# Layer 1 attention of a two-layer diffusion backbone: output products in high and low parts, and their order against the transposes

## The diff under test

The values are kept as a high fp32r part and the rest of it, a low part, side by side in one stationary block of 128 columns (v_att): the high part in the 64 columns whose result rows belong to the head, the low part in the other 64. ScalarE writes the high parts in four pieces, VectorE the low parts by four subtractions, ahead of the first maxima. Of the transposed probabilities ScalarE copies a high part to prT as before, and VectorE then writes a low part (prT_lo), the bank less the high part, in two subtractions for each head; bank 4 or 5 is free only after that. The outputs of a group are eight fp32r products: four with the high and four with the low probabilities, each with the block of 128 columns, so that the far rows hold what the low values give. ScalarE copies the far rows to SBUF (o_far), and VectorE adds them to the near rows while it writes o1. The scaling is shared: heads 0 and 1 of a group by VectorE, 2 and 3 by ScalarE. prT has one place for a group in place of two. On TensorE the outputs of G - 1 stand ahead of the transposes of G. VectorE's order for G is: scaling of two heads, the maxima of G + 1, the sum for the outputs of G - 1, the low probabilities of G. ScalarE's is: exponentials, scaling of two heads, the far rows of G - 1, the four copies.

```diff
--- before.py
+++ after.py
@@ -297,6 +297,10 @@
         mod_wh, mod_wl, MODQ = at_m, at_k, 16
         mod_in2, MODH = act_in, 16
         hT_v = rot_pe
+        at_hi, PROBS = o_pe, 1 + HEADS
+        at_far, FARS = ss_pe, 1 + HEADS
+        at_inv, INVS = y_done, 1 + HEADS
+        at_n2, NORMS = onorm, HEADS
         y_x, Y_X = x1T, 2 * KT
         ranked, paired, RANKED = hw_h, hw_l, [5 * HEADS, 5 * HEADS + 4 * NB]
         tabs, TABS = rms_p, [HEADS, HEADS + ND_MAX // GCH]
@@ -497,7 +501,8 @@
 
 
         A_KV = B_K
-        v1 = ar(A_KV, 1024, b=NB, c=256)
+        v_att = u_hi[:, :, :].rearrange("p a (c q h w d) -> p (a c) q h w d", c=2, q=2, h=2, w=2)
+        o_far = ar(A_OT + 2048, 512)
         qsum = ar(A_KV + 1024, 1024, s=2, t=512)
         A_C1 = A_LN + 4096
         c1 = ar(A_C1, C_ALL - C_KEEP)
@@ -505,7 +510,8 @@
         rawq = ar(A_C1 + 1024, 1024, s=2, t=512)
         rtmp = ar(A_OT + 2048, 1024, s=2, t=512)
         prb = ar(A_C1 + 1024, 2048, s=4, t=512)
-        prT = ar(A_HT, 4096, s=2, c=4, x=4, t=P)
+        prT = u_lo[:, :, :].rearrange("p a (c x t) -> p (a c) x t", c=2, x=4)
+        prT_lo = [v_parts[:, 3, :].rearrange("p (c x t) -> p c x t", c=2, x=4), p_parts[:, :, 0:512].rearrange("p c (x t) -> p c x t", x=4)]
 
 
         q_hi, q_lo = ([h_parts[:, part, 4 * half:4 * half + 4, :].rearrange("p k t -> p (k t)").rearrange("p (j t) -> p j t", j=8)
@@ -1370,7 +1376,11 @@
                 mm(bank[:, far], ident_r, mask_r[:, b, :], start=False, stop=True).then_inc(at_s, 1)
 
             def att_transposes(i):
-                pe.wait_ge(at_n, i + 1)
+                G, x = i // 4, i % 4
+                if x < 2:
+                    pe.wait_ge(at_n2, NORMS + 2 * G + x + 1)
+                else:
+                    pe.wait_ge(at_n, 2 * G + x - 1)
                 if i >= 2:
                     pe.wait_ge(at_tc, i - 1)
                 for c in range(4):
@@ -1381,14 +1391,19 @@
 
                 kv = ATT[G][0]
                 rows = slice((kv % 2) * SWA_D, (kv % 2 + 1) * SWA_D)
-                pe.wait_ge(at_tc, 4 * G + 4)
                 if G == 0:
                     pe.wait_ge(qk_sb, 11)
+                    pe.wait_ge(rope, 11)
                 if G >= 2:
                     pe.wait_ge(at_oc, G - 1)
-                for c in range(4):
-                    last = mm(banks[6 + G % 2][rows, :], v1[:, c, kv * SWA_D:(kv + 1) * SWA_D],
-                              prT[:, G % 2, c, :, :].rearrange("p x t -> p (x t)"), start=(c == 0), stop=(c == 3))
+                pe.wait_ge(at_hi, PROBS + 4 * G + 4)
+                for part in range(2):
+                    if part:
+                        pe.wait_ge(at_tc, 4 * G + 4)
+                    for c in range(4):
+                        probs = (prT_lo[c // 2][:, c % 2] if part else prT[:, c]).rearrange("p x t -> p (x t)")
+                        last = mm(banks[6 + G % 2][:, :], v_att[:, c, kv // 2, kv % 2].rearrange("p w d -> p (w d)"), probs,
+                                  start=(part == 0 and c == 0), stop=(part == 1 and c == 3))
                 last.then_inc(at_o, 1)
 
             for i in range(4):
@@ -1397,10 +1412,10 @@
                 if G < 7:
                     for x in range(4):
                         att_scores(4 * G + 4 + x)
+                if G:
+                    att_outputs(G - 1)
                 for x in range(4):
                     att_transposes(4 * G + x)
-                if G:
-                    att_outputs(G - 1)
             att_outputs(7)
             pe.wait_ge(at_oc, 8)
             mixer_out("wout1", o1, WOUT_ORDER[1])
@@ -1777,7 +1792,8 @@
                         modulate(1, k, 0, hT, 0, hT_done)
             act.wait_ge(qk_pe, 14)
             for i in range(2):
-                ins = af_(v1[:, 2 * i:2 * i + 2, :].rearrange("p b c -> p (b c)"), banks[4 + i][:, :], ACT.Copy)
+                for h in range(2):
+                    ins = af_(v_att[:, 2 * i:2 * i + 2, :, h, h, :], banks[4 + i][:, :].rearrange("p (c q h d) -> p c q h d", c=2, q=2, h=2)[:, :, :, h, :], ACT.Copy)
             ins.then_inc(qk_sb, 1)
 
             def exponentials(i):
@@ -1796,15 +1812,33 @@
 
             def probs_copy(i):
                 act.wait_ge(at_t, i + 1)
-                if i >= 8:
-                    act.wait_ge(at_o, (i - 8) // 4 + 1)
-                af_(prT[:, (i // 4) % 2, :, i % 4, :], banks[4 + i % 2][:, :].rearrange("p (c t) -> p c t", c=4), ACT.Copy).then_inc(at_tc, 1)
+                if i >= 4:
+                    act.wait_ge(at_o, i // 4)
+                af_(prT[:, :, i % 4, :], banks[4 + i % 2][:, :].rearrange("p (c t) -> p c t", c=4), ACT.Copy).then_inc(at_hi, 1)
+
+            def normalise(G):
+                st = stat[:, (G % 2) * 20:(G % 2) * 20 + 20]
+                act.wait_ge(at_inv, INVS + G + 1)
+                for x in range(2, 4):
+                    af_(prb[:, x, :], prb[:, x, :], ACT.Copy, scale=st[:, 12 + x:13 + x]).then_inc(at_n, 1)
+
+            def far_copy(G):
+                kv = ATT[G][0]
+                near, far = (slice(x * SWA_D, (x + 1) * SWA_D) for x in (kv % 2, 1 - kv % 2))
+                act.wait_ge(at_o, G + 1)
+                if G:
+                    act.wait_ge(at_oc, G)
+                af_(o_far[near, :], banks[6 + G % 2][far, :], ACT.Copy).then_inc(at_far, 1)
 
             for G in range(8):
                 for x in range(4):
                     exponentials(4 * G + x)
+                normalise(G)
+                if G:
+                    far_copy(G - 1)
                 for x in range(4):
                     probs_copy(4 * G + x)
+            far_copy(7)
             peer(1)
 
 
@@ -2615,16 +2649,36 @@
                 st = stat[:, (G % 2) * 20:(G % 2) * 20 + 20]
                 dve.wait_ge(at_k, MODQ + G + 1)
                 link(V.tensor_tensor(st[:, 12:16], st[:, 12:16], st[:, 16:20], ALU.add))
-                link(V.reciprocal(st[:, 12:16], st[:, 12:16]))
-                for x in range(4):
-                    V.tensor_scalar(prb[:, x, :], prb[:, x, :], st[:, 12 + x:13 + x], None, ALU.mult).then_inc(at_n, 1)
+                V.reciprocal(st[:, 12:16], st[:, 12:16]).then_inc(at_inv, 1)
+                dve.wait_ge(at_inv, INVS + G + 1)
+                for x in range(2):
+                    V.tensor_scalar(prb[:, x, :], prb[:, x, :], st[:, 12 + x:13 + x], None, ALU.mult).then_inc(at_n2, 1)
 
             def out_copy(G):
                 kv, b = ATT[G]
                 rows = slice((kv % 2) * SWA_D, (kv % 2 + 1) * SWA_D)
-                dve.wait_ge(at_o, G + 1)
-                V.tensor_copy(o1[rows, 4 * (kv // 2):4 * (kv // 2) + 4, b * P:(b + 1) * P],
-                              banks[6 + G % 2][rows, :].rearrange("p (x t) -> p x t", x=4)).then_inc(at_oc, 1)
+                dve.wait_ge(at_far, FARS + G + 1)
+                V.tensor_tensor(o1[rows, 4 * (kv // 2):4 * (kv // 2) + 4, b * P:(b + 1) * P],
+                                banks[6 + G % 2][rows, :].rearrange("p (x t) -> p x t", x=4),
+                                o_far[rows, :].rearrange("p (x t) -> p x t", x=4), ALU.add).then_inc(at_oc, 1)
+
+            def low_probs(G):
+                for i in range(4 * G, 4 * G + 4):
+                    dve.wait_ge(at_hi, PROBS + i + 1)
+                    if i >= 4:
+                        dve.wait_ge(at_o, G)
+                    for x in range(2):
+                        ins = V.tensor_tensor(prT_lo[x][:, :, i % 4, :], banks[4 + i % 2][:, 256 * x:256 * x + 256].rearrange("p (c t) -> p c t", c=2),
+                                              prT[:, 2 * x:2 * x + 2, i % 4, :], ALU.subtract)
+                    ins.then_inc(at_tc, 1)
+
+            dve.wait_ge(qk_sb, 11)
+            for i in range(2):
+                for h in range(2):
+                    ins = V.tensor_tensor(v_att[:, 2 * i:2 * i + 2, :, h, 1 - h, :],
+                                          banks[4 + i][:, :].rearrange("p (c q h d) -> p c q h d", c=2, q=2, h=2)[:, :, :, h, :],
+                                          v_att[:, 2 * i:2 * i + 2, :, h, h, :], ALU.subtract)
+            ins.then_inc(rope, 1)
 
             maxima(0)
             for G in range(8):
@@ -2633,6 +2687,7 @@
                     maxima(G + 1)
                 if G:
                     out_copy(G - 1)
+                low_probs(G)
             out_copy(7)
             ln2 = norms(2, 8, [2, 3], lambda b, half: banks[2 * (b - 2) + half][:, :], lambda b: 1, [[8 + 2 * half + i + 1 for half in range(2)] for i in range(2)])
             peer(1, ln2)
```

## The program it belongs to

```python
def attend(q, k, v, bias=None, sink=None):
    bsz, lq, hq, dh = q.shape
    hkv = k.shape[2]
    grp = hq // hkv
    s = jnp.einsum('bqhgd,bkhd->bhgqk', q.reshape(bsz, lq, hkv, grp, dh), k).astype(F32) * (dh ** -0.5)
    if bias is not None:
        s = s + bias
    ...
        sk = jnp.broadcast_to(sink.astype(F32).reshape(1, hkv, grp, 1, 1), s.shape[:-1] + (1,))
        p = jax.nn.softmax(jnp.concatenate([s, sk], axis=-1), axis=-1)[..., :-1]
    o = jnp.einsum('bhgqk,bkhd->bqhgd', p.astype(v.dtype), v)
    return o.reshape(bsz, lq, hq, dh)

def swa_mixer(hx, hc, w_in, sink, w_out, with_ctx):
    qx, kx, vx = qkv_heads(hx, w_in, SWA_Q_HEADS, SWA_KV_HEADS, SWA_HEAD_DIM)
    qc, kc, vc = qkv_heads(hc, w_in, SWA_Q_HEADS, SWA_KV_HEADS, SWA_HEAD_DIM)
    qx, kx = axial_rope(qx), axial_rope(kx)
    ...
        return attend(q, jnp.concatenate([k, kc], axis=1), jnp.concatenate([v, vc], axis=1), bias, sink)
    yx = unblock(lax.map(block, jnp.arange(s_len // Q_BLOCK))) @ w_out
```

## Baseline

| | us |
|---|---|
| median of 3 runs (lowest, highest) | 2720.21 (2717.95, 2722.85) |
| the profiled execution, its span | 2723.07, 2721.3 |
| granted TensorE clock, mean, as a share of full speed | 0.983 |
| busy over the span: PE, DVE, ACT | 2597.8, 2240.9, 1156.5 |
| start of the outputs' copy (L2626) in three following groups | 1871.40, 1880.69, 1889.97 |
| start of the mask product (L1370) of three following heads of a group | 1881.38, 1882.19, 1882.99 |
| the 32 maxima (L2606), busy together | 20.1 |
| the 8 copies of outputs (L2626), busy together, idle before them | 5.5, 25.7 |

### Its profile

How to read it: one execution, slowest core, us unless ns; L and a number is a source line. 1 busy time by engine, 2 the same in 40 slices (tenths; PEclk the granted TensorE clock), 3 DMA queues, 4 the chain that set the end, 5 groups by cost and what they waited for, 6 DMA issues and landing times. The chain is left out here.

```text
span 2721.3 us, 41668 instructions
## 1 busy us (share of the span) xinstructions
PE 2597.8 (95%) x14062; PEld 2251.0 (83%) x14062; DVE 2240.9 (82%) x4395; ACT 1156.5 (42%) x1914; POOL 851.5 (31%) x666
## 2 busy tenths in 40 slices
PE   7999999999989999999999999899999889999997
PEld 4888875899978999999999999775698668888886
DVE  5888885898877788888878888855488889999999
ACT  5333332333753333333333333325355546656664
POOL 0000001454852344443333333200387412211221
PEclk9999999999999999999999999999999999999999
DMA  6323233235799999998888889630345889999996
GB/s 275 124 78 131 82 134 117 78 132 164 218 332 366 340 333 337 338 340 317 308 308 308 310 310 316 235 117 1 139 148 180 319 334 355 355 339 350 352 355 233
DMA packets 240172, 674.01 MB, mean 248 GB/s; under 512 B 20204, under 2 KB 98644, under 8 KB 235860
## 3 DMA queue, kind: packets, MB, share of 16 engines
q1 hardware_dynamic: 184788, 471.61, 47.9%
q0 software_dynamic: 55296, 201.35, 20.7%
HBM read 631.15 MB, written 41.73 MB: 247 GB/s over the span
## 5 line engine op out<-in xcount | busy, mean ns | idle before, releaser
L1252 PE MATMUL bank<-v_parts,p_parts 128*128 128x512 f32 x3072 | 742.9, 392 | 7.7 <-DVE p_parts L2395 7.7
L1252 PEld LDWEIGHTS bank<-v_parts,p_parts 128*128 128x128 f32 x3072 | 577.5, 189 | 126.5 <-issue 7.4
L1187 PE MATMUL bank<-h_parts,u_hi 128*128 128x384 f32 (+1 forms) x2048 | 505.6, 330 | 1.7 <-DVE u_lo L2356 1.7
L1187 PEld LDWEIGHTS bank<-h_parts,u_hi 128*128 128x128 f32 x2048 | 367.0, 188 | 10.3 <-DVE u_lo L2356 2.3
L2393 DVE TENSOR_TENSOR v_parts<-arena,v_parts 128x1024 fp32r<-128x1024 f32 x256 | 313.9, 1226 | 44.6 <-ACT v_parts L1718 44.0
L1187 PE MATMUL bank<-h_parts,u_lo 128*128 128x384 f32 (+1 forms) x1024 | 337.7, 330 | 0.0
L1718 ACT ACTIVATE v_parts<-arena 128x1024 fp32r<-128x1024 f32 x256 | 269.1, 1051 | 68.9 <-PE bank L1252 51.6
L2724 POOL DMA_INDIRECT arena<-in_v,arena x128 | 196.4, 1534 | 321.5 <-DVE arena L2415 297.7
L1715 ACT ACTIVATE arena<-bank 128x384 f32<-128x384 f32 x104 | 50.9, 490 | 554.7 <-PE bank L1187 549.2
L2356 DVE TENSOR_TENSOR u_lo<-arena,u_hi 128x1024 fp32r<-128x1024 f32 x208 | 253.7, 1220 | 20.1 <-ACT u_hi L1639 18.5
L2724 POOL DMA_INDIRECT arena<-in_ug,arena x128 | 178.2, 1392 | 264.1 <-DVE arena L2408 238.0
(11 more groups left out here) (346 smaller groups left out, 4618.9 us busy)
## 6 DMA issues: line engine op xcount, KB each, us to landing
arena<-in_u SPq DMA_DIRECT2D x256, 512.0 KB
arena<-in_v SPq DMA_DIRECT2D x256, 512.0 KB
arena<-in_wm SPq DMA_DIRECT2D x80, 512.0 KB
gate_scratch<-arena SPq DMA_DIRECT2D x16, 2048.0 KB, 8.7
arena<-in_wst SPq DMA_DIRECT2D x15, 2048.0 KB, 8.1
arena<-gate_scratch SPq DMA_DIRECT2D x30, 768.0 KB
arena<-in_whd SPq DMA_DIRECT2D x8, 2560.0 KB, 9.3
arena<-in_wst SPq DMA_DIRECT2D x8, 1024.0 KB, 11.4
```

The lines of the kernel that those rows point to most:

```text
L1187: last = mm(banks[q][:, 0:ND[p]], w[:, q, col], h[:, k, DS[p]], start=(n3 == 0), stop=(n3 == 3 * KT - 1))
L1252: last = mm(banks[2 + 2 * b + half][:, :], x[:, q, at:at + P], y[:, q, col], start=(first and i == 0), stop=(final and i == 2))
```

## Measured

New time over old: 1.0059, so slower.

| | before | after |
|---|---|---|
| median, us (lowest, highest), 6 runs each | 2721.32 (2717.95, 2723.13) | 2738.16 (2733.17, 2742.53) |
| ratio of after to before | | 1.0059, 95% interval 1.0048 to 1.0071 |
| span of the profiled execution, us | 2721.3 | 2732.1 |
| granted TensorE clock, mean | 0.983 | 0.979 |
| end of the exponentials of group 0 to that of group 7 (seven groups), us | 62.3 | 80.1 |

The change makes the kernel slower by 0.59%; the medians lie 16.8 us apart. In the pair of traces the attention alone took 18.8 us more, up to the first product of the output projection. From there to the end the trace of after took 804.7 us and that of before 811.7.

A forecast was written before the change was run, and what follows sets the result against it. A ring through exponentials, VectorE's low parts and the last transposes and copy was to bound each group: 10.95 us against 9.3, 11.5 us over seven groups, plus about 1 us at the start, giving 2732 us, range 2723 to 2739.

The forecast's parts named there:

- one ring: Attention, exponentials of one group to the next: waiting for VectorE's low parts makes a group 10.95 us instead of 9.3.
- Scaling and maxima: VectorE work between a group's exponentials and the outputs' sum: 5.2 us less 0.8 for two scalings removed, so 4.4 us.
- the sum: VectorE's adding of far to near output rows, ahead of the low parts: 0.7 us per group.
- the low parts of two heads: VectorE's subtractions for heads 0 and 1, which must end before banks 4 and 5 are reused: 1.4 us.
- transposes, copy and signals: End of the group's chain: transposes of head 3 0.65 us, its copy by ScalarE 0.6, signals 0.2.
- Eight fp32r output products: TensorE's outputs of a group: 2.0 us in place of 3.65, at about 0.25 us per product.
- The group before: Attention group of the unchanged kernel, from one run of exponentials to the next: taken as 9.3 us.
- The forecast's own terms: Added time in the attention: 11.5 us over seven groups, and about 1 us for low values ahead of the first maxima.
- The rival: VectorE's low parts overlap better, TensorE alone sets the group: 1.65 us less each, kernel 2708 us; chance of faster 0.10.
- The 1 us for the low values ahead of the first maxima: Start of the attention: VectorE's low values ahead of the first maxima add about 1 us.
- The last group: Last attention group, before the output projection: shorter products and a longer chain of copies come out even.

## Afterwards

### Why the kernel got slower, and where the forecast was right and wrong

The forecast was 2732 us, slower by 0.45%, by one ring, the chain of work from the exponentials of one group to those of the next: each group would take 10.95 us in place of 9.3, since the transposes of the last two heads wait until VectorE has written the low probabilities of the first two. The kernel took 2738.16 us (ratio 1.0059, interval 1.0048 to 1.0071). Direction and main mechanism were right; one cost, the clock, was missing.

- **The main cause is the low probabilities on VectorE.** They hold the two banks of the transposes, and they stand behind the maxima and the outputs' sum. With them left out, and all 64 output products still run, five of seven groups took 9.2 us, the seven 66.7 us in place of 80.1 (62.3 before the change), and the kernel 2725.58 us, a ratio of 1.0010 in place of 1.0059. Of the 4.4 us that are left in the seven groups, 3.3 lie in the first three, which had been shorter before, and 1.5 in one with a stretch of half clock. At full clock, with the low probabilities in, a group took 10.4 to 10.7 us. It is their place in the ring that counts and not VectorE's load: VectorE was busy for 7.74 of 11 us around the full-clock group, and with the same work in another order, the outputs' sum behind the low probabilities, a full-clock group took 10.16 us in place of 10.68.

- **The ring's terms were right in size.** In the one group of the changed kernel that ran wholly at full clock, the timeline reads:

```profile
1905.23 0.17 DVE L2651 TENSOR_TENSOR small<-small 128x4 f32<-128x4 f32 x1 [2.01 <-ACT small L1811]
...
1905.64 0.88 DVE L2655 TENSOR_SCALAR arena<-arena,small 128x512 f32<-128x512 f32 x2
1906.44 2.48 DVE L2640 TENSOR_REDUCE small<-bank 128x1 f32<-128x512 f32 x4
...
1909.55 0.69 DVE L2661 TENSOR_TENSOR arena<-bank,arena 64x512 f32<-64x512 f32 x1
1910.28 0.42 DVE L2671 TENSOR_TENSOR v_parts<-bank,u_lo 128x256 fp32r<-128x256 f32 x1
1910.62 0.41 DVE L2671 TENSOR_TENSOR p_parts<-bank,u_lo 128x256 fp32r<-128x256 f32 x1
1910.95 0.41 DVE L2671 TENSOR_TENSOR v_parts<-bank,u_lo 128x256 fp32r<-128x256 f32 x1
...
1911.18 1.29 PE L1387 MATMUL bank<-const,arena 128*128 128x128 f32 x8 [1.81 <-DVE p_parts L2671]
1911.28 0.41 DVE L2671 TENSOR_TENSOR p_parts<-bank,u_lo 128x256 fp32r<-128x256 f32 x1
...
1913.00 0.68 ACT L1808 ACTIVATE arena<-bank,small 128x512 f32<-128x512 f32 x1
```

  Scaling and maxima take 4.3 us (forecast 4.4), the sum 0.7 (0.7), the low parts of two heads 1.4 (1.4), and from there to the next exponentials it is 1.3 us (transposes, copy and signals, 1.45). This group took 10.68 us against 10.95 forecast. Eight fp32r output products took 1.9 us for a group at full clock (1896.28 to 1898.16 us), near the forecast (2.0), but the 1.7 us that this saves on TensorE turned into waiting.

- **The step that failed: TensorE was taken to stay at full clock.** Before, it was busy for 9.66 of 10 us in the middle of this stage and the granted clock was 1.00 from 1840 us on. In the changed kernel it stood idle twice in a group, for 1.3 to 1.8 us for the low parts and for 1.35 us for the exponentials; the clock fell from 2.4 to 1.2 GHz four times in the seven groups and was 0.87 on average. A group with it took up to 12.98 us, as the scores then came 1.5 us apart for each head in place of 0.8, and the maxima, the outputs and the sum waited for them. With five surplus products in each gap the mean was 0.98 and seven groups took 73.1 us in place of 80.1: 7.0 us, more than the 6 us by which the forecast fell short. The kernel so filled took 2733.23 us, near the forecast, though its interval (1.0029 to 1.0056) and that of the changed kernel overlap, so for the clock's share the traces speak more clearly than the totals. The mean clock of the whole execution points the same way, 0.979 to 0.981 in six runs of the changed kernel and 0.982 to 0.985 in six with the gaps filled. The Trainium skill says the same of the direction, in "TensorE: Matmul & The Clock Gate", section "Part 1: The HAM clock gate": how busy the engine has lately been decides whether it gets the full or the half clock. The traces agree in so far as the mean of 0.87 is made of two levels (0.50 from 1878 to 1884 us, 1.00 from 1885 to 1891 us) and filled gaps gave 1.00 from the second group on.

- **The group before was read as 9.3 us from the start.** Its first three periods were 8.71, 8.03 and 8.38 us, and seven took 62.3 us, not 65. The ring with the gaps filled costs 73.1 less 62.3, 10.8 us, and 11.5 was forecast. That these two are so near is partly luck: the low estimate of the loss per early group and the high one of the ring (10.95 for 9.8 in the first group and 10.4 to 10.7 in the others) nearly cancelled. The forecast's own terms, 11.5 and 1 us on 2720.2, add up to 2732.7 us, a little more than the 2732 it gave.

- **The rival did not come about.** That TensorE alone would set the group and give 2708 us needs the low parts off the ring; even with them left out the groups took 9.2 us, about what a group took before (9.3), because the outputs now stand between the scores and the transposes (0.8 us to the first score, 3.3 of scores, 1.9 of outputs and 3.2 of transposes and copies in that timeline). The order lengthens a group by itself: the old kernel with only the order changed took 2733.13 us (1.0037), its groups 10.85 us in place of 9.3. The new form shortens what stands in between from 3.65 to 1.9 us, which fits the 9.2 us (10.85 less 1.75 is 9.1); the low parts then add 1.2 to 1.5 us.

- **Smaller terms.** The 1 us for the low values ahead of the first maxima can't be read from one trace each: the first exponentials end at 1836.6 us before and at 1835.6 to 1838.5 us in the kernels with the new form. The last group, forecast as even, took 11.7 us to the output projection in the changed kernel with a clock of 0.69 from 1916 to 1927 us, 9.7 us with the gaps filled, and 10.8 us before.

- **Open.** The new form with the transposes ahead of the outputs wasn't tried, since it needs a second place for the transposed probabilities; so it isn't shown whether the low parts could be hidden in that order. Nor is it shown why the clock fell in some groups and not in others, and each group time here is from one trace of its kernel.

### What to carry to other kernels

When two engines are almost equally loaded, find the ring that leads from one group's first instruction to that of the next, through every engine and every buffer that must come free, and add new work to that ring before counting what it saves on the busiest engine. A second reader of a PSUM bank, such as a subtraction behind a copy, holds the bank for as long as that reader's queue is long, so look at what stands ahead of it there. And a change that takes work from a TensorE without gaps can open gaps, as here: put a lower clock in the range of the forecast.

### What the runs showed of the hardware that was not expected

The same kind of gap did not always cost the clock. With the sum moved behind the low parts, TensorE was busy for only 7.3 of 10 us, with gaps of 1.31 and 1.35 us in a group, and still had the full clock for four groups, while in each of the three groups before them it fell for a part (0.76 and 0.94 in the windows of two). Windows of that kernel:

```profile
1847.00:1860.00 13.00, 10.30 (x43) 8.13 (x42) 7.73 (x20) 7.22 (x17) 0.00 (x0) 0.76 0.00 1
1860.00:1872.00 12.00, 9.30 (x47) 7.41 (x47) 7.73 (x21) 7.31 (x19) 0.00 (x0) 0.94 0.00 0
1872.00:1882.00 10.00, 7.30 (x41) 5.76 (x40) 7.55 (x20) 6.94 (x16) 0.00 (x0) 1.00 0.01 2
1882.00:1892.00 10.00, 7.31 (x41) 5.78 (x40) 7.64 (x20) 6.81 (x17) 0.00 (x0) 1.00 0.00 1
```

A busy share read from such windows therefore doesn't tell by itself which group will lose the clock, and busy time counted at half clock is longer for the same work: the group of 12.98 us shows 10.2 us busy in its window for what takes about 7.7 at full clock.
